# Attention in a two-layer decoder: squared queries as the stationary operand of their sums, and one matmul for the scores of both full-length key branches

## What was changed

The sums of the squared queries are made with the roles of the operands exchanged. For each head and each block of 128 tokens the 128x128 block of `squares` is the stationary operand, and a single column of ones is the moving one. The result has a token on each partition, 128x32 in all, in the form of `q_scale`. So the two transposes of L723 and their semaphore go; root, inverse and scaling work on 128x32 in place of 16x256, and the scaling takes the place of the copy at L621, behind the two multiplications of the keys.

In the loop over units the two matmuls of L742 and L744 become one. The selected and the window keys lie 1024 elements apart in `scratch`, so one access pattern with two blocks reads both.

```diff
@@ attention, names @@
-        r_q = area[0:16, 3840:3840 + T]
@@ attention_act @@
             act.wait_ge(square_sums, 3)
-            act.activation(r_q, banks[0:16, 1, 0:T], ACT.Sqrt, scale=1.0 / HD, bias=eps[0:16, :]) \
+            act.activation(q_scale, banks[:, 1, 0:32], ACT.Sqrt, scale=1.0 / HD, bias=eps[:, :]) \
                 .then_inc(rms_taken, 1)
@@ attention_dve @@
             dve.wait_ge(rms_taken, 3)
-            dve.reciprocal(r_q, r_q).then_inc(query_rms_inverted, 1)
-            dve.wait_ge(query_rms_inverted, 1)
-            dve.tensor_scalar(r_q, r_q, float(HD) ** -0.5, None, ALU.mult).then_inc(rms_inverted, 1)
+            dve.reciprocal(q_scale, q_scale).then_inc(query_rms_inverted, 1)
             dve.wait_ge(key_rms_spread, 1)
...
             last.then_inc(keys_normed, 1)
-            dve.wait_ge(query_rms_turned, 1)
-            dve.tensor_copy(q_scale, banks[:, 2, 0:32]).then_inc(keys_normed, 1)
+            dve.wait_ge(query_rms_inverted, 1)
+            dve.tensor_scalar(q_scale, q_scale, float(HD) ** -0.5, None, ALU.mult).then_inc(keys_normed, 1)
@@ attention_pe @@
                 if h % TPC == 0:
                     pe.wait_ge(queries_squared, h // TPC + 1)
-                last = pe.matmul(banks[0:16, 1, 0:T], pick[:, NH - 1 - h:2 * NH - 1 - h],
-                                 squares[:, T * h:T * (h + 1)], start=(h == 0), stop=(h == NH - 1))
+                for qb in range(2):
+                    last = pe.matmul(banks[:, 1, 16 * qb + h:16 * qb + h + 1],
+                                     squares[:, T * h + P * qb:T * h + P * (qb + 1)], ones[:, 0:1], start=True,
+                                     stop=True, skip_group_check=True)
             last.then_inc(square_sums, 1)
...
-            pe.wait_ge(rms_inverted, 3)
-            for qb in range(2):
-                last = pe.transpose(banks[:, 2, 16 * qb:16 * (qb + 1)], r_q[:, P * qb:P * (qb + 1)],
-                                    ident[0:16, 0:16])
-            last.then_inc(query_rms_turned, 1)
-
@@ attention_pe, score @@
-                pe.matmul(banks[:, i % 2, 0:keys], query, k_slc[:, T * g:T * g + keys], start=True, stop=True,
-                          skip_group_check=True)
-                pe.matmul(banks[:, i % 2, T:T + keys], query, k_win[:, T * g:T * g + keys], start=True,
-                          stop=True, skip_group_check=True)
+                pe.matmul(banks[:, i % 2, :].rearrange("p (b k) -> p b k", b=2)[:, :, 0:keys], query,
+                          scratch[:, 4096:6144].rearrange("p (b k) -> p b k", b=2)[:, :, T * g:T * g + keys],
+                          start=True, stop=True, skip_group_check=True)
```

More of the change, by code:

```diff
@@ L422, in build @@
         key_rms_spread = sem("key_rms_spread")
-        query_rms_turned = sem("query_rms_turned")
         keys_normed = sem("keys_normed")
```

## The computation

```python
q = rms_norm(proj[..., :N_HEADS * HEAD_DIM].reshape(B, T, N_KV, GROUP, HEAD_DIM), q_gain)
...
scale = HEAD_DIM ** -0.5
...
s = jnp.einsum('bqgrd,bngd->bgrqn', qi, k_cmp) * scale - sl * d_cmp       # 15 keys
...
s = jnp.einsum('bqgrd,bgqkd->bgrqk', qi, ks) * scale - sl * d_slc         # all 256 keys
...
s = jnp.einsum('bqgrd,bkgd->bgrqk', qi, kw) * scale - sl * d_win          # window: all 256 keys
```

## Baseline

| | |
|---|---|
| runs before, three | 2595.48, 2597.26 and 2597.9 us, median 2597.26 |
| the profiled execution | 2595.26 us, of which its span is 2593.5 us |
| TensorE matmuls busy | 2519.0 us (97%), 14006 instructions |
| TensorE weight loads busy | 2171.8 us (84%) |
| VectorE busy | 2154.8 us (83%) |
| ScalarE busy | 1252.8 us (48%) |
| GpSimd busy | 376.6 us (15%) |
| mean granted TensorE clock | 0.979 |

### Its profile

One profiled execution on the slowest core, in us unless ns is written; L12 is line 12 of the kernel. 1 busy time (PEld: TensorE's weight loads), 2 busy tenths in 40 slices (PEclk: granted clock), 3 DMA queues, 4 the chain that ended last, 5 costly groups with the idle time before them and its releaser, 6 DMA issues.

```text
span 2593.5 us, 38552 instructions
## 1 busy us (share of the span) xinstructions
PE 2519.0 (97%) x14006; PEld 2171.8 (84%) x14006; DVE 2154.8 (83%) x2593; ACT 1252.8 (48%) x1654; POOL 376.6 (15%) x205
## 2 busy tenths in 40 slices
PE   6989999998999999999999999999999999999999
PEld 4868888887888888888878888788788888888887
DVE  7889898999999899988998877678989756765666
ACT  3436444535554355445544444573555435543553
POOL 0000110231120012001141300373112001200110
PEclk8999999999999999999999979899999999999999
DMA  9999688886878877887767877207677655555554
GB/s 368 372 358 338 256 329 339 328 328 254 307 277 321 325 278 284 307 333 275 280 254 269 316 271 293 104 1 288 261 292 273 238 189 195 180 193 191 183 178 146
DMA packets 94312, 685.49 MB, mean 264 GB/s; under 512 B 10465, under 2 KB 10465, under 8 KB 11233
## 3 DMA queue, kind: packets, MB, share of 16 engines
q1 hardware_dynamic: 93746, 681.27, 70.2%
q10 hardware_dynamic: 432, 2.38, 0.2%
HBM read 681.51 MB, written 2.10 MB: 264 GB/s over the span
## 4 chain that ended last, share of the span: by engine, by line
PE 75%; DVE 9%; DMA 3%; issue 2%; ACT 2%; POOL 0%; DVEq 0%; ACTq 0%; SPq 0%
PE banks L1516 46%; PE banks L1520 23%; DVE w_lo L1091 3%; DMA raw<-in_stream 3%; DVE raw L1107 2%; PE banks L778 1%; ACT w_hi L922 1%; DVE temp L1175 1%; PE banks L1491 1%; PE banks L742 1%; PE banks L764 1%; PE banks L781 1%; DVE scratch L852 1%; DVE x_res L1211 0%; PE banks L744 0%
## 5 line engine op out<-in xcount | busy, mean ns | idle before, releaser
L1091 DVE TENSOR_TENSOR w_lo<-raw,w_hi 128x1024 fp32r<-128x1024 f32 x841 | 1095.6, 1325 | 312.0 <-ACT w_hi L922 309.8
L922 ACT ACTIVATE w_hi<-raw 128x1024 fp32r<-128x1024 f32 x841 | 876.1, 1056 | 989.2 <-PE banks L1520 589.1
L1516 PE MATMUL banks<-h_op,w_hi 128*128 128x512 f32 x3808 | 1199.8, 396 | 6.9 <-DVE w_lo L1091 6.3
L1520 PEld LDWEIGHTS banks<-h_op,w_lo 128*128 128x128 f32 x3808 | 716.8, 188 | 169.7
L1520 PE MATMUL banks<-h_op,w_lo 128*128 128x256 f32 x3808 | 749.5, 278 | 0.0
L1516 PE MATMUL banks<-act_op,w_hi 128*128 128x512 f32 x2176 | 685.3, 396 | 0.6 <-DVE act_op L1252 0.3
L1516 PEld LDWEIGHTS banks<-h_op,w_hi 128*128 128x128 f32 x3808 | 581.2, 189 | 9.5 <-issue 5.6
L1107 DVE CUSTOM_DVE_ANT_0 raw<-raw,c_all 128x2048 f32<-128x2048 f32 x224 | 550.6, 2474 | 13.6 <-ACT c_all L896 9.7
L1520 PEld LDWEIGHTS banks<-act_op,w_lo 128*128 128x128 f32 x2176 | 409.5, 188 | 96.9
L1520 PE MATMUL banks<-act_op,w_lo 128*128 128x256 f32 x2176 | 428.0, 278 | 0.0
L1516 PEld LDWEIGHTS banks<-act_op,w_hi 128*128 128x128 f32 x2176 | 331.9, 189 | 1.8 <-issue 0.9
(11 more groups left out here) (162 smaller groups left out, 1403.7 us busy)
## 6 DMA issues: line engine op xcount, KB each, us to landing
raw<-in_stream SPq DMA_DIRECT2D x645, 1024.0 KB, 5.5
x_res<-in_x SPq DMA_DIRECT2D x1, 2048.0 KB, 11.3
out_x<-x_res SPq DMA_DIRECT2D x4, 512.0 KB, 5.0
mix_area<-in_w_s ACTq DMA_DIRECT2D x1, 1024.0 KB, 9.9
mix_area<-in_b_s ACTq DMA_DIRECT2D x1, 1024.0 KB, 14.4
small<-in_small SPq DMA_DIRECT2D x1, 682.0 KB, 16.3
attn_area<-in_pos ACTq DMA_DIRECT2D x1, 273.0 KB, 5.7
c_all<-in_c SPq DMA_DIRECT2D x1, 8.0 KB
```

The source lines that it names most:

```text
L922: act.activation(w_hi[:, out, 0:n], raw[:, slot, half:half + n], ACT.Copy).then_inc(hi_ready, 1)
L1091: dve.tensor_tensor(w_lo[:, out, 0:n], raw[:, slot, half:half + n], w_hi[:, out, 0:n].bitcast(F32), ALU.subtract).then_inc(stream, 2 if ch ...
L1516: pe.matmul(banks[:, g + j, :], hi[:, k, P * j:P * (j + 1)], operand[:, kt, :], start=(kt == 0), stop=False, skip_group_check=True)
L1520: last = pe.matmul(banks[:, g + j, 0:T], lo[:, k, P * j:P * (j + 1)], operand[:, kt, 0:T], start=False, stop=(kt == last_kt), skip_group_c ...
```

## Measured

New time over old: 1.0024, so close to no change.

The changed kernel is slower by about a quarter of a per cent: 2600.62 us median of 20 runs (2595.56 to 2607.26) against 2595.52 us of the kernel before, measured again beside it in 20 runs (2587.06 to 2599.43). The ratio is 1.0024, with a 95% interval of 1.0016 to 1.0032. That is +6.2 us by the ratio and +5.1 by the medians. The interval leaves out 1, so the kernel is slower; but it reaches to both sides of 0.2% (5.2 us), where the prediction draws its line between slower and no change, and on which side of that line the kernel lies these runs don't tell. The median before was 1.7 us lower in these runs than in the three shown ahead.

What follows compares the result with a forecast made beforehand. TensorE was taken to bound the kernel. Sums +4.9, spreading +2.5, root and transposes 0, fused scores -0.3 gave +7.1 us: 2604.3 us against a median of 2597.26, range 2597.0 to 2608.4.

Steps and rivals of the forecast that it cites:

- What bounds: Whole kernel: TensorE, matmuls busy 97% of the span, so whatever it does longer is added unless it fills a wait.
- The sums: Squared-query sums: 64 one-column passes, clock falling to half after 1.9 us; 11.9 us in all, +4.9, bounds +3.0 to +6.6.
- The spreading: Key norms' spreading behind the sums: starts at half clock; +2.5 us, the middle of +1.7 and +3.4.
- The case behind the lower bound: Spreading of the key norms: clock back after 3.5 us, about 8 passes slow, +1.7 us.
- Root, inverse, transposes: Query-norm work between sums and loop: savings already covered by the spreading or the key multiplication; 0 us, bounds -0.1 to +0.1.
- The fused scores: One score matmul for both branches in the unit loop: hidden weight loads go; -0.3 us, bounds 0 and -0.6.
- The 0.86 and 0.43 us: Sign expected in the profile after: the fused score matmul's time for a large and for a small unit.
- The loop's clock: Two falls to half clock around the loop's start may land otherwise; 1 us down and up allowed.
- The sum: Whole kernel: 4.9 + 2.5 + 0 - 0.3 = +7.1 us, a forecast median of 2604.3 us, 0.27% more.
- rival 1: Clock stays at full in the query sums: sums +0.2 us, loop -0.3, no change at 2597.2 us; chance 0.17.
- rival 2: One-column pass of the sums cheaper than its load in `cmp`, 0.07 us: 2594.5 us at full clock; chance 0.06.
- rival 3: Loop starts warm: half of its two early half-clock stretches goes, -7.7 us, 2589.5 us, faster; chance 0.03.

Runs made afterwards that it cites:

- e5: The changed kernel with the 32 one-column matmuls of the query sums done twice; ratio to the kernel before 1.0082.
- e2: The changed kernel with the two separate score matmuls of before, so only the query sums are new; ratio to the kernel before 1.0016.
- e9: The changed kernel with the spreading of the key norms over 128 partitions, 112 of them zeros, in place of 16; ratio to the kernel before 1.0017.
- e3: The changed kernel with 128 columns of ones per query-sum matmul, heads looped per token block after waiting for all squares; ratio to the kernel before 1.0002.
- e6: e3 with the spreading of the key norms between the two halves of the sums and VectorE's part reordered; ratio to the kernel before 0.9999.
- e8: The kernel before with the spreading of the key norms moved in front of head 8 of the old sums, VectorE's lines reordered; ratio 1.0004.
- e1: The kernel before with only the scores of both long branches fused into one matmul; ratio to the kernel before 1.0004.
- e7: e6 with the gates' sigmoid ahead of the root on ScalarE and TensorE's last wait shortened; ratio to the kernel before 0.9994.
- e10: e7 with the spreading of the key norms over 128 partitions in place of 16; ratio to the kernel before 0.9984.

## Review

### Why the prediction was right

**What bounds.** TensorE, and nothing covered its delay: behind the attention core both kernels take the same 842.4 us.

**The sums.** Right in mechanism, a little too high in size. I had +4.9 us with 1.9 us at full clock; the profile has +3.95, since the clock fell after 2.7 us (1635.1 - 1632.4). Over the kernels with this form the fall came 1.7 us (e5), 1.9 (e2), 2.1 (e9) and 2.7 us after the start, so this is a matter of where it lands; in e2 and e9 the sums took 11.76 and 11.50 us, next to the 11.9 predicted. The durations of a pass, 0.112 and 0.213 us, hold: 0.1125 in e3, and at half clock 23.80 / 112 = 0.2125 in e5. That all but 0.2 us of the loss in the sums is the clock is shown by e3.

**The spreading.** The term was mis-sized: +2.5 us as the middle of 1.7 and 3.4, and +3.47 in the trace, all sixteen passes at half clock. I had written that no row told which. e9 shows what decides: with 128 partitions in use the clock comes back within it, with 16 it doesn't. The case behind the lower bound, that L717 does as well as the wide matmuls behind `cmp`, was thus not open to it.

**Root, inverse, transposes.** 0, right: L717's end to the first scores was 3.07 us and is 3.06. What the change saves on VectorE (1.39 us at the inverse) lay under the spreading, as stated. It becomes worth something only where the multiplications are moved ahead: 2.55 us from the sums to the first scores in e6 with the short form, 3.4 in e8 with the long one.

**The fused scores.** I took -0.3 us; it is -0.1 by the pairs (16 x 0.006), within the bounds. e1 is consistent with it: from the sums to the first scores it takes the same 13.73 us as before. The 0.86 and 0.43 us that I named for L734 as a sign are the streaming alone; with the load that isn't hidden it is 0.96 and 0.54, as in the working above them.

**The loop's clock.** I allowed 1 us down and up for it, and no row gave that size. The loop's time came out the same, -0.04 us, and here the prediction was lucky: over the twelve kernels the loop took 96.7 to 101.4 us, and the third stretch at 0.50, the 10.0 us at the loop's end, was not in the prediction at all. That the two early stretches are there because the engine idles was not shown either: e9 has the idle time and starts its loop at 1.00.

**The sum.** +7.1 us predicted; +7.38 in the stretch of the profiled executions, +5.1 by the medians and +6.2 (4.2 to 8.3) by the ratio. That the sum is so near is luck in part: the sums came out 0.95 us lower than predicted, the spreading 0.97 higher, and the two cancel. The median is 3.7 us under the 2604.3 predicted. Of that, 1.7 is that the median of before came down; the other 2.0 is that the medians differ by 5.1 us and not by 7.1; the interval of the ratio, 4.2 to 8.3 us, holds both.

**Rivals.** The clock stayed in none of the kernels with one column or 32 (rival 1). A pass didn't get cheaper than its load (rival 2): the 0.112 of `cmp` held. The Trainium skill (TensorE: Matmul & The Clock Gate, section "Back-to-back issue gap") has about 81 ns a matmul for a stream of loads and matmuls of 128 columns; e3, which is such a stream in float32, took 112.5 ns. The loop started at half clock in the change (rival 3). In e7 and e10, with the idle time gone, and in e9, with the idle time still there, it starts at 1.00, so the mechanism exists, but needs another cause than the change gives. The rule of the Trainium skill (TensorE: Matmul & The Clock Gate, section "Why this matters for your kernels") that the clock is lost in idle gaps between bursts of matmuls doesn't cover this case: e5 has 23.8 us at 0.50 without a gap.

### What to carry to other kernels

Exchanging the operands of a matmul, so that the big one is loaded and a narrow one streams, was free in time at best here (64 loads took what 32 passes of 256 columns took), and with 1 and with 32 columns it lost TensorE's clock, which the matmuls behind it paid for as well. Where such a form is wanted for the shape of its result, try a wider moving operand, up to what the load hides, 128 columns here, and let the spare columns be overwritten. Where a run of matmuls uses few partitions, try padding with zeros to the full 128; it took 1.4 us off the spreading in e9 and, with the sums behind it, 3.6 off e7 in e10. Look at the granted clock of each stretch before and after. And ask of a shorter chain on a side engine what covers it: here it paid only after the work that covered it had been moved.

And split a stretch before comparing it: in e7 a gain of 3.1 us was all in a loop whose code had hardly changed, and came from where its clock fell.

### What the runs showed that I had not expected

Gapless matmuls of 256 columns on 16 partitions lost the clock like one-column matmuls did. In e6, e7 and e8 it fell 2.4 to 2.8 us after their start, though the work ahead of them was at 1.00, and the following 32 or 16 passes took 5.95 to 6.32 us in place of 3.6. With 128 partitions, same columns, it didn't happen (e10, 1.00 throughout).

In the kernel before, the clock was at 1.00 to the end of the spreading and fell in the wait behind it:

```profile
1647.30:1649.90 2.60, 0.05 (x1) 0.00 (x1) 2.57 (x3) 0.00 (x0) 0.00 (x0) 0.81 0.00 0
```

In e9, with 128 partitions, it did not fall in a wait of the same length. Whether this fall comes from the idle time, as the prediction takes it, or in part from the 16 partitions ahead of it, stays open: e9's clock had come back only 1.5 us before its wait, and no kernel has a spreading over 128 partitions at full clock with the wait behind it.

What stays open is the spread of whole executions, up to 16 us for one kernel (e6, 2584.33 to 2600.36). Part of it may be where the clock falls, which in the attention loop alone makes up to 4.7 us between kernels; which part, these runs don't tell, since each kernel has one profiled execution.
